# A hybrid decoder step on one core: 32-byte shifts of weight and activation tiles in the on-chip memory

## What was changed

`epsc` (4 bytes per partition, so 32 with rounding) moves from between `h_hi` and `h_lo` to ahead of the gain vectors. Everything between its new and its old place moves up by 32 bytes; `h_lo` and all behind it stay. `y_lo` loses the 32 bytes between it and `y_hi`. With the start of the slab at a multiple of 64 bytes, the starts of the tiles modulo 64 are:

| tile | before | after |
|---|---|---|
| `w_raw`, `w_hi`, `w_lo` | 0 | 32 |
| `h_hi` (and `xg`) | 0 | 32 |
| `h_lo` | 32 | 32 |
| `y_hi` | 32 | 32 |
| `y_lo` | 0 | 32 |
| `m_hi`, `m_lo` | 32, 0 | 32, 0 |

`gmix`, `gffn`, `gfin`, `rstd` and `pt_sb` move by 32 bytes as well. No instruction, size, wait or transfer is added or taken away.

```diff
@@ -186,6 +186,7 @@
         fix = Region(base, base + 93152)
         ident = fix("ident", [P, P])
         ones = fix("ones", [P, P])
+        epsc = fix("epsc", [P, 1])
         gmix, gffn, gfin = fix("gmix", [P, KD]), fix("gffn", [P, KD]), fix("gfin", [P, KD])
         rstd = fix("rstd", [P, T])
         pt_sb = fix("pt_sb", [1, NB * NPG], I32)
@@ -194,8 +195,6 @@
         w_lo = fix("w_lo", [P, SLOTS, KU * P], F32R)
         h_at = fix.at
         h_hi = fix("h_hi", [P, KD, T], F32R)
-
-        epsc = fix("epsc", [P, 1])
         h_lo = fix("h_lo", [P, KD, T], F32R)
         R = fix.at
 
@@ -326,8 +325,8 @@
-        y_hi = at(0, 28160)("y_hi", [P, KF1, T], F32R)
-        y_lo = at(28192, 56352)("y_lo", [P, KF1, T], F32R)
+        rf = at(0, 56320)
+        y_hi, y_lo = rf("y_hi", [P, KF1, T], F32R), rf("y_lo", [P, KF1, T], F32R)
```

## What the kernel has to compute

```python
h = rmsnorm(x, norm_mix)
z = h @ w_in                       # 2048 x about 14000: inputs of three mixers, gates
o_a, o_b, o_c = dsa_attention(...), moba_attention(...), retention(...)
m = (jax.nn.sigmoid(g_a) * (o_a @ w_pa) + jax.nn.sigmoid(g_b) * (o_b @ w_pb)
     + jax.nn.sigmoid(g_c) * (o_c @ w_pc))
x = x + m @ w_out
f, c_new = conv_ffn(rmsnorm(x, norm_ffn), ...)   # 2048 -> 2 x 5504 -> 2048
x = x + f
```

## Baseline

| | |
|---|---|
| median of 3 runs | 2411.33 us (2408.61 to 2412.37) |
| the profiled execution | 2412.37 us, span 2410.7 us |
| mean granted TensorE clock | 0.996 of full speed |
| busy | TensorE 98%, weight loads 94%, VectorE 59%, ScalarE 38%, GpSimd 13% |
| DMA queue that carries the weights | 47.5% of the 16 engines' span |

### Its profile

The page is one execution under the profiler, slowest core; times in us unless marked ns, Lnnn a source line. Parts: engine busy times, 40 slices in busy tenths (PEclk is TensorE's granted clock), DMA queues, the critical chain, the costliest instruction groups (busy, mean ns, idle before and its releaser), DMA issues.

```text
span 2410.7 us, 44511 instructions
## 1 busy us (share of the span) xinstructions
PE 2374.0 (98%) x17200; PEld 2276.8 (94%) x17208; DVE 1410.3 (59%) x2093; ACT 918.4 (38%) x1274; POOL 313.7 (13%) x626
## 2 busy tenths in 40 slices
PE   8999999999999999999999999999999999999997
PEld 7978999999999898888899999999999999999997
DVE  5545568899897445444445645666653446666443
ACT  5334343433434444334333344333333333333332
POOL 1135110000002223332200011000000000000001
PEclk9999999999999999999999999999999999999998
DMA  7447545556558888989675544444445544444553
GB/s 229 146 131 240 177 139 180 181 171 209 196 182 280 293 281 291 301 278 313 230 261 192 189 152 147 148 153 154 149 145 152 152 155 153 154 149 155 146 152 105
DMA packets 174387, 458.69 MB, mean 190 GB/s; under 512 B 24971, under 2 KB 74491, under 8 KB 174049
## 3 DMA queue, kind: packets, MB, share of 16 engines
q1 hardware_dynamic: 141040, 372.31, 47.5%
q0 software_dynamic: 26080, 75.67, 9.7%
q10 hardware_dynamic: 7056, 7.88, 0.9%
HBM read 425.27 MB, written 27.52 MB: 188 GB/s over the span
## 4 chain that ended last, share of the span: by engine, by line
PE 94%; DMA 1%; DVE 1%; ACT 1%; issue 1%; POOLq 0%; DVEq 0%; POOL 0%; SPq 0%; ACTq 0%
PE ps L779 86%; PE ps L1005 1%; PE ps L1046 1%; PE ps L852 1%; ACT w_hi L1087 1%; DMA vpg<-in_cache_a_v 1%; DMA vpg<-in_cache_b_v 1%; PE ps L1028 1%; PE ps L976 0%; DMA xT<-in_x 0%; PE ps L968 0%; PE ps L864 0%; PE ps L919 0%; PE ps L959 0%; PE ps L955 0%
## 5 line engine op out<-in xcount | busy, mean ns | idle before, releaser
L1334 DVE TENSOR_TENSOR w_lo<-w_raw,w_hi 128x1024 fp32r<-128x1024 f32 (+1 forms) x622 | 750.7, 1207 | 798.2 <-ACT w_hi L1087 794.1
L779 PE MATMUL ps<-h_hi,w_hi 128*128 128x320 f32 x3696 | 1148.9, 311 | 12.3 <-DVE w_lo L1334 11.1
L779 PE MATMUL ps<-h_lo,w_hi 128*128 128x320 f32 x3696 | 1140.8, 309 | 0.0
L779 PE MATMUL ps<-h_hi,w_lo 128*128 128x320 f32 x3696 | 1138.8, 308 | 0.0
L1087 ACT ACTIVATE w_hi<-w_raw 128x1024 fp32r<-128x1024 f32 (+1 forms) x622 | 647.5, 1042 | 800.6 <-PE ps L779 782.9
L779 PEld LDWEIGHTS ps<-h_hi,w_hi 128*128 128x128 f32 x3696 | 696.5, 188 | 51.4 <-issue 47.7
L779 PEld LDWEIGHTS ps<-h_hi,w_lo 128*128 128x128 f32 x3696 | 695.8, 188 | 0.0
L779 PEld LDWEIGHTS ps<-h_lo,w_hi 128*128 128x128 f32 x3696 | 693.9, 188 | 0.7
L779 PE MATMUL ps<-y_hi,w_hi 128*128 128x320 f32 x688 | 212.5, 309 | 1.6 <-DVE yt L1406 1.6
L779 PE MATMUL ps<-y_lo,w_hi 128*128 128x320 f32 x688 | 212.2, 309 | 0.0
L779 PE MATMUL ps<-y_hi,w_lo 128*128 128x320 f32 x688 | 210.5, 306 | 0.0
(11 more groups left out here) (320 smaller groups left out, 2068.7 us busy)
## 6 DMA issues: line engine op xcount, KB each, us to landing
w_raw<-in_w_in SPq DMA_DIRECT2D x258, 512.0 KB, 4.9
w_raw<-in_ffn_up SPq DMA_DIRECT2D x86, 512.0 KB, 3.9
w_raw<-in_ffn_gate SPq DMA_DIRECT2D x86, 512.0 KB, 3.7
w_raw<-in_ffn_down SPq DMA_DIRECT2D x80, 448.0 KB, 3.4
kpg<-in_cache_b_k SPq DMA_DIRECT2D x128, 128.0 KB, 4.5
vpg<-in_cache_b_v POOLq DMA_DIRECT2D x128, 128.0 KB, 5.0
kpg<-in_cache_a_k SPq DMA_DIRECT2D x128, 128.0 KB, 4.2
vpg<-in_cache_a_v POOLq DMA_DIRECT2D x128, 128.0 KB, 4.8
```

Of the source, the lines that this page charges most:

```text
L779: mm = mmul(bank[q][:, 0:T], wp[:, s, cols], xp[:, x.k0 + k, :], start=(x.first and k == 0 and t == 0), stop=(x.last and k == x.nk - 1 and ...
L1334: tt(w_lo[:, s, 0:n], w_raw[:, s, 0:n], w_hi[:, s, 0:n].bitcast(F32), ALU.subtract).then_inc(w_lo_done, 1)
```

## Forecast, written ahead of the run

The prediction took TensorE to bound the kernel, with no work added or removed. It summed 2411.3 + 0 (moving side) + 0 (weights' conversions and transfers, off the path) to about 2411.5 us, range 2405 to 2420.

## Timing with the edit

The kernel now needs 0.72% more time.

| | before | after |
|---|---|---|
| median | 2411.85 us (2408.61 to 2413.02, 4 runs) | 2428.76 us (2427.34 to 2429.49, 4 runs) |
| span of the profiled execution | 2410.7 us | 2427.4 us |
| TensorE busy, weight loads busy | 2374.0, 2276.8 us | 2391.0, 2293.7 us |

The ratio is 1.0072, 95% interval [1.0056, 1.0086]: slower by about 17 us, against the 2411.5 us forecast.

What follows compares the result with a forecast made beforehand.

Steps and rivals of the forecast that it cites:

- TensorE's moving side: Moving operands of TensorE's matmuls: starting at 32 instead of 0 modulo 64 was put at 0 us, hi/lo pairing included.
- three stretches of the trace before: Stretches from 1550, 1850 and 1420 us, streaming h, y and m: 144.5, 144.9 and 144.4 ns a matmul.
- about what one missing record makes: Pace of the three stretches: it stays within 0.4 ns while reads at 32 go from one to two in three.
- The 50 us window at 1550 us: Stretch streaming h_hi at 0 and h_lo at 32: 50 us over 346 matmuls, 144.5 ns each.
- TensorE is the bound: TensorE bounds the kernel where the change acts, holding 94% of the chain of waits.
- The conversions on ScalarE and VectorE: Writing w_hi (1042 ns) and w_lo (1207 ns): even 10% more, 0.22 us in a unit, stays inside the slack.
- The weights' transfers: Weight transfers in the projections: DMA share near a half, so off the path.
- The way to slower that it named: Each weight-block load from 32 holds TensorE 0.42 ns longer: about 6 us, 2418 us; chance of slower by over 0.2%: 0.20.

## Looking back

### Why the prediction was wrong

**The cause.** TensorE sets the time, and it is slower where the rounded part and the rest of an activation (`x_hi`, `x_lo`) start at the same place modulo 128 bytes. Three matmuls (`w_hi` with `x_hi`, `w_hi` with `x_lo`, `w_lo` with `x_hi`) then take 440 ns from start to start. With the 32 bytes between them that the kernel before had, they take 433.4 or 436 to 437 ns. The change took away this offset for h and for y. With h_hi and h_lo alike and no weight tile moved, the kernel took 2425.61 us beside 2409.48 (ratio 1.0069, against the change's 1.0072). With y_hi and y_lo alone made alike it took 2413.74 us beside 2409.48, half of it in the stages of y; the other half was a stage of h that ran at its slower pace with nothing moved in it. Where one tile lies against the weights doesn't explain this: after the change h_hi lies against them as before and only h_lo has moved, and in the run with the weights in place only h_hi had moved; both take 440 ns. By the starts in the traces before and after, the stages of h lost 15.5 us, those of y 2.1 us, and those of m won 0.8 us: together 16.8 us, where the span grew by 16.7.

**The step that failed.** The prediction said that TensorE's moving side costs 0 us, "with the pairing of hi and lo included". It compared three stretches of the trace before (the products with h, y and m, at 144.5, 144.9 and 144.4 ns a matmul) and concluded that where a moving operand starts doesn't matter. That is true of a start taken alone: with the whole layout moved by 32 bytes the kernel took 2410.31 us beside 2409.29. But in all three stretches hi and lo lay 32 bytes apart modulo 128, so none of them showed the case that the change makes. The case was in the trace: `oa_hi`/`oa_lo` and `ob_hi`/`ob_lo`, the inputs of `w_pa` and `w_pb`, start alike, and three of their dense matmuls take 440 ns before and after the change. This row gives the forecast nearly at once. Against 433.4 to 437 it is 3 to 6.6 ns for three matmuls, and with 3696 + 688 such triples of h and y an estimate of 13 to 29 us.

**A second step: the size of the noise.** The prediction called 0.4 ns of spread "about what one missing record makes", though y and m themselves lay 0.5 ns apart. Nothing was missing: the trace holds all 14,688 matmuls of these products, 3696 in each h group. And over 14,688 matmuls 0.4 ns each is 5.9 us, more than 0.2% of the time. A claim of "no change" on a kernel of so many equal steps needs the pace to about 0.2 ns. Windows of 50 us, with two or three matmuls too many at the edges, don't give it. Windows of 230 us do: in the second half of the FFN the count fell from 1594 to 1571, 1.4%. In the first half the change cost less, 1583 to 1571, as that half already ran in the slower of the two paces that the offset allows. The 50 us window at 1550 us lay in it.

**What held.** TensorE is the bound. The conversions on ScalarE and VectorE take the same 1042 and 1207 ns at the new starts. The weights' transfers stayed off the path: the wait for w_lo went from 11.1 to 11.5 us.

**The way to slower that it named** was weights that start at 32 modulo 64, one clock for each load, for 2418 us. It fails both ways. With the weights unmoved the loss was there (2425.61 us). With the weights moved and the offsets of h and y kept, three matmuls of h took 433.4 to 437 ns as before, and the kernel took 2414.3 us beside 2409.48. There y and m had come to lie at other distances from the weights and had slowed to 440 ns, which by their stages is 2.2 and 0.8 us of the 4.8; the rest isn't accounted for.

**The spacing of the matmuls.** In "TensorE: Matmul & The Clock Gate", section "Back-to-back issue gap", the Trainium skill says that in a stream of load and matmul pairs both set the spacing. This case agrees: at a granted clock of 1.00, 320 columns at 2.4 GHz are 133.3 ns, and the measured distance is 144.4 to 146.7 ns. In the same page's section "Step-by-step: what each phase is for" the Trainium skill says that the moving operand and the weight load have separate read ports, and that loading the next weights takes no read bandwidth from the running matmul. By that alone, where a tile lies would make no difference to the pace. Here it makes up to 1.5% (440 against 433.4 ns), and where the weights lie against the activations seems to change it as well: w_out went from 437 to 433.4 ns as the weights moved by 32 bytes under an unmoved m. The measurement decides.

**What stays open.** Why 128 bytes, and what TensorE gains when the two starts differ, was not found. At equal starts three matmuls are 1056 clocks of 2.4 GHz, which is three times 320 + 32. At the best they are 1040, 16 fewer; that the loads' reads meet the moving reads is a guess. The period of 128 bytes rests on h: three matmuls took 440 ns at distances of 0 and 128 bytes, and in the FFN 433.3 ns at 64. In `w_in` the distance of 64 bytes was hardly better than none (438.6 ns against 439.8), and the kernel with it took 2418.75 us beside 2409.48. With 128 bytes the weights lay 128 bytes lower, and m, with its two starts still 32 bytes apart, slowed from 433.4 to 440 ns; so a longer period against the weights isn't excluded. It isn't settled either which offsets to the weights are good, nor what picks the pace at the same addresses (433.4 or 436.4 ns of h in the FFN, 433.3 or 440 ns of y with a gap of 64 bytes).

### What to carry to other kernels

Where TensorE is dense and alternates between two moving operands, their starts relative to each other are worth a run: 32 bytes of padding were worth up to 1.5% of each matmul here, 64 bytes won that in some stages and next to nothing in others, 128 bytes won nothing, and laying the tiles end to end made them start alike, as their sizes were multiples of 128 bytes. A change that only moves tiles is not a change of nothing; before forecasting "same", look in the trace for a stage that already has the new relation between the tiles, not only the new address of each. And multiply any spread that is called noise by the number of instructions that would bear it.

### What the runs showed of the hardware

Distances from one `x_hi, w_hi` to the next in dense units, by the starts of hi and lo relative to the weights, modulo 128, over all profiles (the steady pace of a stage, or its mean where the units differ):

| hi, lo relative to the weights | ns for three matmuls | seen in |
|---|---|---|
| 0, 0 | 440 | h and y after the change, and with a gap of 128 |
| 32, 32 | 440 | h alike with the weights unmoved; y alone made alike; oa after |
| 64, 64 and 96, 96 | 440 | oa before; oa where all behind h lay 64 bytes higher, with the weights as after |
| 0, 32 | 433.4 or 436.4 | h before, in the FFN; m after (433.4) |
| 0, 32 | 434.7, units from 433 to 438 | h before, in w_in |
| 0, 32 (m, weights 128 bytes lower) | 440 | m with a gap of 128 |
| 32, 64 | 437 | y and m before |
| 0, 64 | 433.3 | h with a gap of 64, in the FFN |
| 0, 64 | 438.6, units from 433 to 443 | the same h in w_in |
| 64, 0 | 433.3 or 440 | y with a gap of 64, first and second stage |
| 64, 96 | 440 | m with a gap of 64; y and m where the weights moved and the offset of 32 was kept |

Inside the triple the gain isn't spread evenly. In the dense second half of the FFN the three distances are 140, 145 and 148.3 ns before the change, and 146 to 147 ns each after it.
